# The short convolution's partial sum in the unit's PSUM bank

**Profile.** The page is one execution under the profiler, slowest core; times in us unless marked ns, Lnnn a source line. Parts: engine busy times, 40 slices in busy tenths (PEclk is TensorE's granted clock), DMA queues, the critical chain, the costliest instruction groups (busy, mean ns, idle before and its releaser), DMA issues.

```text
span 1535.2 us, 25515 instructions; the slowest of 8 cores (1526.0 to 1535.2 us)
## 1 busy us (share of the span) xinstructions
PE 1382.7 (90%) x10822; PEld 1110.6 (72%) x10822; DVE 907.5 (59%) x1315; ACT 642.0 (42%) x924; POOL 251.2 (16%) x134
## 2 busy tenths in 40 slices
PE   5999999999979799999999999999677869777997
PEld 3888888888757687877887887777576647565675
DVE  4443444346799854544563555589748384637886
ACT  5232232224365524214323324356333646365775
POOL 1000000000663000000000000233224456540000
PEclk9999999999999899999999999999889779898999
DMA  4333333223412222222222222213123344447896
GB/s 137 121 96 96 96 96 96 96 86 91 146 57 81 69 84 70 69 83 70 83 74 80 70 73 67 73 59 95 56 84 85 111 136 139 130 133 256 279 318 229
DMA packets 47344, 167.75 MB, mean 109 GB/s; under 512 B 5280, under 2 KB 5424, under 8 KB 47232
## 3 DMA queue, kind: packets, MB, share of 16 engines
q1 hardware_dynamic: 45648, 161.04, 33.7%
q0 software_dynamic: 1296, 4.56, 1.1%
q10 hardware_dynamic: 288, 0.52, 0.1%
HBM read 165.58 MB, written 0.52 MB: 108 GB/s over the span
## 4 chain that ended last, share of the span: by engine, by line
PE 65%; DVE 17%; ACT 7%; DMA 5%; issue 4%; POOL 1%; POOLq 0%; SPq 0%; DVEq 0%; ACTq 0%
PE acc L1250 18%; PE acc L1251 17%; PE acc L1252 17%; ACT w_hi L510 2%; DMA w_raw<-in_w_gu 2%; DVE vf L892 2%; DVE kf L892 2%; DVE w_lo L792 2%; PE acc L1270 2%; PE aux L1397 2%; DVE dn_TTc L1008 1%; POOL w_lo L483 1%; PE acc L1271 1%; PE acc L1272 1%; PE aux L1387 1%
## 5 line engine op out<-in xcount | busy, mean ns | idle before, releaser
L510 ACT ACTIVATE w_hi<-w_raw 128x1024 fp32r<-128x1024 f32 (+2 forms) x308 | 320.0, 1043 | 672.6 <-PE acc L1252 558.6
L1250 PE MATMUL acc<-xh,w_hi 128*128 128x512 f32 (+2 forms) x1040 | 418.8, 403 | 34.9 <-DVE w_lo L792 14.1
L1251 PE MATMUL acc<-xl,w_hi 128*128 128x512 f32 (+2 forms) x1040 | 405.2, 390 | 0.0
L1252 PE MATMUL acc<-xh,w_lo 128*128 128x512 f32 (+2 forms) x1040 | 404.4, 389 | 0.0
L483 POOL TENSOR_TENSOR w_lo<-w_raw,w_hi 128x1024 fp32r<-128x1024 f32 (+1 forms) x90 | 218.7, 2439 | 1120.3 <-ACT w_hi L510 1120.2
L792 DVE TENSOR_TENSOR w_lo<-w_raw,w_hi 128x1024 fp32r<-128x1024 f32 (+1 forms) x218 | 261.0, 1203 | 75.6 <-ACT w_hi L510 74.1
L1250 PEld LDWEIGHTS acc<-xh,w_hi 128*128 128x128 f32 (+1 forms) x1040 | 199.3, 192 | 83.5 <-issue 24.1
L1252 PEld LDWEIGHTS acc<-xh,w_lo 128*128 128x128 f32 (+1 forms) x1040 | 199.5, 192 | 41.3
L1251 PEld LDWEIGHTS acc<-xl,w_hi 128*128 128x128 f32 (+1 forms) x1040 | 199.9, 192 | 40.4 <-issue 3.2
L1250 PE MATMUL acc<-hh,w_hi 128*128 128x512 f32 x352 | 141.2, 401 | 0.0
L1252 PE MATMUL acc<-hh,w_lo 128*128 128x512 f32 x352 | 138.1, 392 | 0.0
(11 more groups left out here) (288 smaller groups left out, 1756.0 us busy)
## 6 DMA issues: line engine op xcount, KB each, us to landing
w_raw<-in_w_gate SPq DMA_DIRECT2D x44, 512.0 KB, 3.5
w_raw<-in_w_up SPq DMA_DIRECT2D x44, 512.0 KB, 3.5
w_raw<-in_w_gu SPq DMA_DIRECT2D x44, 512.0 KB, 5.8
w_raw<-in_w_mix SPq DMA_DIRECT2D x40, 512.0 KB, 3.9
w_raw<-in_w_down SPq DMA_DIRECT2D x32, 512.0 KB, 3.5
w_raw<-in_w_dn SPq DMA_DIRECT2D x22, 512.0 KB, 5.6
w_raw<-in_w_k SPq DMA_DIRECT2D x16, 512.0 KB, 3.5
w_raw<-in_w_v SPq DMA_DIRECT2D x16, 512.0 KB, 3.5
```

Of the source, the lines that this page charges most:

```text
L510: A(his[b][:, 0:w], raws[r][:, 0:w], ACT.Copy).then_inc(w_hi_done, 1)
L1250: MM(o, hi[:, k, :], a[:, k, part], start=(k == 0), stop=False)
L1251: MM(o, hi[:, k, :], z_[:, k, part], start=False, stop=False)
L1252: last = MM(o, lo[:, k, :], a[:, k, part], start=False, stop=(k == kt - 1))
```

**Old kernel.**

| | us |
|---|---|
| median of three runs | 1536.34 |
| the three runs | 1534.42, 1536.34, 1539.16 |
| span of the profiled execution, slowest core (core 6) | 1535.2 |
| spans of the eight cores | 1526.0 to 1535.2 |
| TensorE matmuls busy | 1382.7 (90%) |
| VectorE busy | 907.5 (59%) |
| ScalarE busy | 642.0 (42%) |
| GpSimd busy | 251.2 (16%) |

**Reference program.**

```python
def causal_depthwise_conv(x, w):
    k_len, c = w.shape
    return lax.conv_general_dilated(
        x, w[:, None, :].astype(x.dtype), window_strides=(1,),
        padding=[(k_len - 1, 0)], dimension_numbers=("NWC", "WIO", "NWC"),
        feature_group_count=c)
...
    qkv = jax.nn.silu(causal_depthwise_conv(qkv, conv_w))
    q, k, v = jnp.split(qkv, [DN_QK, 2 * DN_QK], axis=-1)
    q = l2norm(q.astype(f32).reshape(b, s, DN_HEADS, DN_DK))
    k = l2norm(k.astype(f32).reshape(b, s, DN_HEADS, DN_DK))
```

**Modification.** The partial sum of the taps is kept in the unit's PSUM bank (`part`, a view of `acc`), and only the last tap writes `kf`, `vf` or `qf`. So the bank counts as read when the convolution is done, and not when it has been scaled. The last three scaled columns of the first half are computed from the bank and not copied from `conv_in`, and in the second half they are brought back by a multiplication by ones and not by a copy.

```diff
             if u in conv_index:
-                return cv["in"], conv_index[u] + 1
+                return cv["done"], conv_index[u] + 1
...
+                kept = None if u.kind == "q" else halo[:, row - HEADS, 0:TAPS - 1]
                 dve.wait_ge(acc_done, u.u + 1)
                 if conv_index[u]:
                     dve.wait_ge(cv["done"], conv_index[u])
-                if u.p == 0 and conv_index[u]:
-                    dve.wait_ge(pad, 2 + conv_index[u])
                 src = conv_late if u in late else conv_in
                 if u.kind == "q":
                     TT(src[:, 0:n + TAPS - 1], a[:, first:], rstd[1][:, first:], mult).then_inc(cv["in"], 1)
                 else:
                     if u.p:
-                        nc.vector.tensor_copy(src[:, 0:TAPS - 1], halo[:, row - HEADS, 0:TAPS - 1]).then_inc(pad, 1)
+                        dve.wait_ge(pad, 2 + row - HEADS + 1)
+                        TT(src[:, 0:TAPS - 1], kept, ones[:, 0:TAPS - 1], mult).then_inc(pad, 1)
+                    else:
+                        TT(kept, a[:, n - TAPS + 1:n], rstd[1][:, n - TAPS + 1:n], mult).then_inc(pad, 1)
                     TT(src[:, TAPS - 1:TAPS - 1 + n], a[:, :], rstd[1][:, :], mult).then_inc(cv["in"], 1)
...
-                step(TS(dst, src[:, TAPS - 1:TAPS - 1 + n], vecs[:, tap + TAPS - 1:tap + TAPS], None, mult))
-                for j in range(TAPS - 2, -1, -1):
-                    ins = STT(dst, src[:, j:j + n], vecs[:, tap + j:tap + j + 1], dst, mult, add)
-                    if j:
-                        step(ins)
-                ins.then_inc(cv["done"], 1)
-                if u.p == 0:
-                    nc.vector.tensor_copy(halo[:, row - HEADS, 0:TAPS - 1], conv_in[:, n:n + TAPS - 1]).then_inc(pad, 1)
+                part = a[:, 0:n]
+                step(TS(part, src[:, TAPS - 1:TAPS - 1 + n], vecs[:, tap + TAPS - 1:tap + TAPS], None, mult))
+                for j in range(TAPS - 2, 0, -1):
+                    step(STT(part, src[:, j:j + n], vecs[:, tap + j:tap + j + 1], part, mult, add))
+                STT(dst, src[:, 0:n], vecs[:, tap:tap + 1], part, mult, add).then_inc(cv["done"], 1)
```

**After the run.** Faster: a run takes 0.76% less time than it did.

The changed kernel takes 0.9924 of the time of the kernel before, with a 95% interval of 0.9897 to 0.9952: some 11.7 us less of 1536.34 us. The median over all 18 executions is 1532.51 us against 1537.94 us; the comparisons here leave out executions in which a die ran over 1% slower at a lower clock, or that took over 1.5% more than the fastest, five of the 18. The page of the profiled execution (core 6, its own time 1532.98 us, span 1531.2 us) gives busy times of the engines, and the second view the chain that ended last.

What follows compares the result with a forecast made beforehand. It took the 395 to 505 us chain to run mostly through VectorE, with TensorE nearly full; TensorE gains of 7, 2, 2 and 3 us summed to 14 us, giving 1522 us, range 1508 to 1534 us.

Steps and rivals of the forecast that it cites:

- Steps with a PSUM operand don't wait for GpSimd: Where q, k and v are projected: SBUF-only VectorE steps wait behind GpSimd instructions, those with a PSUM operand do not.
- The price of a step: VectorE's convolution with the partial sum in PSUM: about 0.69 us per tap step, at most 0.69 us per first tap.
- 34 us forecast for 14 units: VectorE from 395 to 505 us: some 34 of 70.4 us go, little of it reaching the end.
- TensorE's wait for the low halves of the next input: TensorE waited 9.0 us for VectorE's low halves of the second half's input; 7 counted as gained.
- TensorE's waits for GpSimd's weights: TensorE waited 5.0 us for weights that GpSimd splits; 2 counted as gained.
- Slow matmuls: Matmuls following TensorE's idle times, counted together with stalls on late q and v convolutions: 3 us gained.
- The second projection stage: TensorE waited 2.9 us there for VectorE's scaled keys; 2 counted as gained.
- The later release of the bank: Bank free only at the last tap, some 2.5 us later; no TensorE wait expected, as four banks give room.
- The 1545 us: Time named if a third of the worst case comes true; chance of slower 0.06.
- worst case: TensorE waits for banks in late units: half of 40 at 2.5 us, 50 us less the 14, about 1572 us.
- The three carried columns: Their copies, 0.7 us each, become small steps reading PSUM: 14 times about 0.16 us, 2.2 us of VectorE.
- The forecast of 14 us less: Whole kernel: summed gains of 14 us, likeliest time 1522 us; chance of faster by over 0.3% is 0.85.

**Why the prediction was right, and where its terms were not.**

The main cause: the taps of the convolution, which read and wrote SBUF only, waited for GpSimd's instructions, and with the partial sum in PSUM they don't. In the first projection stage a tap fell from 1.2 us (k) and 1.0 us (v) to 0.756 us and the first tap of k from 1.7 us to 0.755 us. The test that shows it: with the taps left in SBUF and GpSimd's instructions cut to 8 columns the taps took 0.752 us by themselves, and that kernel and the changed one with the same cut took 1506.0 and 1505.7 us, the same. These are spans of undisturbed cores, the ones whose pair had a mean clock grant of at least 0.95; by this measure the kernel before takes 1528.8 us and the changed one 1508.8 us. The first projection stage alone fell from 176.8 to 161.0 us, and with the short GpSimd instructions it took 160.1 us with the taps in SBUF and 161.0 us with the sum in PSUM.

The Trainium skill states this on its page SBUF — State Buffer, section Who interferes with whom: a VectorE instruction with two SBUF inputs contends with a GpSimd instruction that reads SBUF, one with at most one SBUF input outside the 2-port modes doesn't, and `tensor_scalar` can enter such a mode. The traces here agree: taps with two SBUF inputs at 1.2 us and `tensor_scalar` at 1.7 us beside GpSimd, 0.756 and 0.755 us with a PSUM operand.

Point by point:

- Steps with a PSUM operand don't wait for GpSimd: right, for all 160 taps of the 40 units: with the partial sum in PSUM none took over 0.76 us on any core.
- The price of a step. I took 0.69 us for a tap and at most 0.69 us for the first tap, from a step with one PSUM input. Measured 0.756 and 0.755 us. The first tap is even longer than its undisturbed 0.49 us in SBUF. VectorE's saving in the stage was sized well all the same: 34 us forecast for 14 units; a unit's taps and small step took 5.5 us before and 3.2 us after, 32 us over 14. The forecast left out the six first taps of v, 6.4 us before.
- TensorE's wait for the low halves of the next input: I counted 7 of 9.0 us as gained. This step failed. It fell by 2.1 us only, to 6.9 us. After the change the chain of waits goes to it through ScalarE's table loads, logarithms and exponentials of the key norm (477.3 to 484.3 us), the last v unit, four scalings of keys and only then the low halves; that chain stands at the end of the stage, whether the stage ends early or late.
- TensorE's waits for GpSimd's weights: I counted 2 of 5.0 us as gained; all of it went. The waits for the squares of the key norm, 3.0 and 1.5 us, were not in the sum at all, and went too. ScalarE came earlier to the weights and the squares because the convolutions it waits for came earlier.
- Slow matmuls: I put at most part of 3 us on them. TensorE's matmuls of the stage took 5.3 us less, as its grant was 0.5 (1.2 GHz in place of 2.4 GHz) in fewer stretches behind idle times; the stage's mean grant rose from 0.94 to 0.98. Waits of 10.4 us and 5.3 us of clock make the stage's 15.7 us on core 0, where the terms that I put into this stage came to 12 us at most.
- The second projection stage: I counted 2 of TensorE's 2.9 us wait for the scaled keys as gained. This failed too: the wait was 3.3 us after. The second half is still worth something: with PSUM in the first half only the gain on undisturbed cores was 15.0 of 20.0 us. With PSUM in the second half only it was 2.5 us (ratio 0.9983, 0.9963 to 1.0002). The traces place the missing 5.0 us in two stretches (medians of undisturbed cores): from the first unit of the second projection stage to the last q unit the changed kernel took 175.5 us and the one with PSUM in the first half only 178.8 us, and behind the last q unit, where no convolution is left, 349.6 and 353.1 us. The cores of one kernel lie up to 7 us apart in each, and why the second stretch is shorter is open.
- The later release of the bank: right that it costs nothing that can be measured. Alone it gave a ratio of 0.9996 (0.9974 to 1.0018) and a first stage of 176.9 us. The bank comes free 3.2 us after the first pass, where I said 2.5 us. The 1545 us that I named for a third of the worst case doesn't follow from its terms: a third of the 36 us that lead to 1572 us gives 1548 us, and a third of the 50 us, less the 14, gives 1539 us. Nothing else rests on it.
- The three carried columns, which I had only in VectorE's sum, are worth 4.0 us of the time when they alone are changed (ratio 0.9970, 0.9956 to 0.9983).

The forecast of 14 us less is near the measured 11.7 us (ratio 0.9924, 0.9897 to 0.9952), but in part by luck, as two misses offset each other: undisturbed cores gain 20.0 us, 6 more than the sum, and part of it is lost again on pairs of cores whose TensorE was granted 0.81 for a while. In the profiled execution that stretch ran from about 504 to about 664 us on cores 6 and 7, behind the first stage, where TensorE is busy 98% of the time and every slower matmul counts; it cost 16.8 us. Pairs of cores with a mean grant below 0.95 can be priced against the undisturbed cores of the same execution. In the kernel before and the one with only the carried columns changed, none of 20 pairs lost over 9 us. In the four kernels with the short first stage (the changed one, the one with PSUM in the first half only and the two with GpSimd's instructions cut), 20 of 33 lost 11 to 26 us. So the same disturbance was mostly free before and is mostly dear after. It is no rule: with the long first stage two pairs in other executions, at 0.943 and 0.939, lost 11 and 22 us. Why it cost so little before is only argued: if it covers a stage where TensorE waits for VectorE, it costs little. No profile of a kernel with the long first stage caught one, so where it lay there is open, and so is why it sets in.

**What to carry to other kernels.**

When an instruction's mean is well above its median or its minimum, look at what the other engines do at that moment, here GpSimd, before shortening it. Keeping an intermediate in a PSUM bank that the unit has anyway freed VectorE's taps from waiting for GpSimd, at 0.756 us a tap where SBUF alone needs 0.752; but the first tap, `tensor_scalar` on one SBUF tensor, gets dearer undisturbed (0.755 against 0.49 us), so it pays only beside a busy GpSimd. And a wait in the list is no saving by itself: ask what set it, since here the longest one, 9.0 us, fell only to 6.9 us, while those for GpSimd's weights and ScalarE's squares, 9.5 us together, went completely.

**What the runs showed of the hardware.**

- `tensor_scalar` from SBUF takes 0.49 us for 128x512 f32 into SBUF and 0.755 us into PSUM; for 128x128, 0.288 and 0.355 us. The Trainium skill's page VectorE: DVE Perf Modes, section Why PSUM operands drop a tier, says that a PSUM operand keeps fp32 at the single rate, and the traces agree.
- The wait goes both ways. GpSimd's squares and sums of 128x512 took a mean of 1.26 and 1.58 us beside SBUF-only taps and 1.07 and 1.31 us beside the PSUM ones; cut to 128x8 they took 0.52 and 0.50 us beside the SBUF-only taps and 0.20 us each beside the PSUM ones.
- In the second half the multiplication of three columns by ones, both inputs in SBUF, still waited: 0.16 us undisturbed and up to 2.4 us, a mean of 0.48 us over 13, the same as the copy it replaced (0.48 us).
- A grant of 0.81 made the 128x512 matmuls of 520 to 660 us take 433 to 457 ns in the records, by group, in place of 390 to 409 ns.
